# Four more groups of the first feed-forward's input projection and three of four groups of two down-projections as seven block products

### What does this kernel compute?

```python
def swiglu_ffn(h, w_ffn_in, w_ffn_out):          # block 1, D_FF = 2816
    gate, up = jnp.split(h @ w_ffn_in, 2, axis=-1)
    return (jax.nn.silu(gate) * up) @ w_ffn_out
...
def conv_ffn(h, w_up, conv_w, conv_b, w_down):   # block 2, D_FF_2 = 2816
    u = jnp.einsum('bsd,df->bsf', h, w_up)
    up = jnp.pad(u, ((0, 0), (CONV_WIDTH_2 - 1, 0), (0, 0)))
    u = conv_b + sum(conv_w[j] * up[:, j:j + S] for j in range(CONV_WIDTH_2))
    gate, val = u[..., :D_FF_2], u[..., D_FF_2:]
    return jnp.einsum('bsf,fd->bsd', jax.nn.silu(gate) * val, w_down)
...
x = x + jnp.einsum('bsm,md->bsd', mixed, w_out[l])
x = x + conv_ffn(rms_norm(x, ffn_norm_w[l]), w_up[l], conv_w[l], conv_b[l], w_down[l])
```

### What was edited?

- ffn_in0: groups 4 to 7 are folded too (seven products); groups 0 to 3 stay ordinary. The input block sums are now made by VectorE beside groups 0 and 1 of ffn_in0, their last block beside group 4; the modulation columns (`last_column`) stay beside each group. ffn_out0 has no such sums any more, and GpSimd's angles start with it.
- Blocks of the inner dimension are now the even and the odd chunks, not the first and the last four.
- down0 and down1: group 0 stays ordinary, groups 1 to 3 are folded. The differences of input blocks are made pair by pair beside the up groups (`pair_sums`, `pair_lows`), the last block after them (`first_parts`), and block results are added into x by VectorE in halves of 256 columns. Two filler matmuls stand before down0.
- The split of mix_out2's first weights is cut in four pieces after four heads of the attention.
- Buffers and semaphores are moved to make room.

```diff
-FOLDS = ["ffn_in1", "ffn_in2"]
+FOLDS = {"ffn_in0": 4, "ffn_in1": 0, "ffn_in2": 0, "down0": 1, "down1": 1}
...
+T_SUMS, T_PARTS = 8, 4
+PAIR_SUMS, DOWN_SUMS, DOWN_PARTS = 3, 15, 5
...
+        EVEN, ODD = slice(0, 8, 2), slice(1, 8, 2)
+        A11, A12, A21, A22 = ((k, cols) for cols in (slice(0, P), slice(P, 2 * P)) for k in (EVEN, ODD))
...
+        B11, B12, B21, B22 = ((k, cols) for k in (EVEN, ODD) for cols in (slice(0, S // 2), slice(S // 2, S)))
...
             for r, n in enumerate(FFN_PARTS):
-                if r:
-                    folded(st[f"ffn_in{r}"])
-                else:
-                    gemm(st["ffn_in0"], h_hi, h_lo, ready=("made_lo", MADE["pre_ffn"], 0))
+                if r == 0:
+                    gemm(st["ffn_in0"], h_hi, h_lo, ready=("made_lo", MADE["pre_ffn"], 0), steps=(0, 1))
+                    gemm(st["ffn_in0"], h_hi, h_lo, steps=(1, FOLDS["ffn_in0"] // 2))
+                folded(st[f"ffn_in{r}"], *h_parts, T_PARTS)
...
+                stage, ready = st[f"down{r}"], ("mid_lo_done", 8 + FC + PART_AT[r], 0)
+                if r == 0:
+                    for seeded in (5, 6):
+                        keep_busy(bank[seeded], 1)
+                if r < 2:
+                    weights(stage.g0)
+                    first_group(stage, mid_hi, mid_lo, 0, ready)
+                    folded(stage, [mid_hi] + [m_hi[:, k] for k in range(3)], [mid_lo] + [m_lo[:, k] for k in range(3)],
+                           T_PARTS + DOWN_PARTS * (r + 1))
...
+            def fold_seed(stage, g, p, to):
+
+                name = stage.name
+                act.wait_ge(sem["fold_mm"], mm_count[name, g, p])
+                if g - 2 >= FOLDS[name] and not name.startswith("down"):
+                    act.wait_ge(sem["fold_out"], read_count[name, g - 2, 4])
+                else:
+                    act.wait_ge(sem["group_free"], stage.g0 + g - 1)
+                A(region(g, to), region(g, to - 1), ACT.Copy).then_inc(sem["fold_seed"], 1)
 
...
+            def late_high():
+
+                act.wait_ge(sem["tile_done"], 2 * (st["ffn_in0"].g0 + FOLDS["ffn_in0"]))
+                A(block_of(h_hi, B12), t4_f[:, :, :], ACT.Copy).then_inc(sem["t_hi_done"], 1)
...
+            def mix_high(piece):
+
+                two = slice(2 * piece, 2 * piece + 2)
+                if piece == 0:
+                    act.wait_ge(raw_full[0], 16 * (st["mix_out2"].g0 // 2 + 1))
+                    act.wait_ge(sem["tile_done"], 2 * st["mix_out2"].g0 - 2)
+                last = A(w_hi[0][:, two, :], raw[0][:, two, :], ACT.Copy)
+                if piece == 3:
+                    last.then_inc(sem["w_hi_done"], 1)
+
...
+                    if part < 2 and s:
+                        act.wait_ge(sem["t_sum"], T_SUMS + DOWN_SUMS * part + PAIR_SUMS * (i + 1))
+                        pair_of = lambda t: t[:, :, bass.ds(i, 1), :].rearrange("p j a n -> p j (a n)")
+                        A(pair_of(m_hi), pair_of(m_f), ACT.Copy).then_inc(sem["t_hi_done"], 1)
...
+
+                begin = FOLDS[stage.name]
+                for _ in fold_highs(stage, begin):
+                    pass
+                for g in range(begin, stage.n):
+                    final = g == stage.n - 1
+                    highs = iter(()) if final else fold_highs(stage, g + 1)
+                    next(highs, None)
+                    fold_seed(stage, g, 1, 2)
+                    next(highs, None)
+                    if g == begin:
+                        act.wait_ge(sem["t_sum"], T_SUMS + DOWN_SUMS * (part + 1))
+                        act.wait_ge(sem["tile_done"], 2 * (stage.g0 + begin))
+                        A(block_of(mid_hi, B12), m4_f[0][:, :, :], ACT.Copy).then_inc(sem["t_hi_done"], 1)
+                    fold_seed(stage, g, 6, 3)
+                    next(highs, None)
+                    if final:
+                        split_hi(stage.next, 0, 0, 0)
+                    next(highs, None)
...
+            for k in range(FOLDS["ffn_in0"]):
+                def ahead():
+                    if k + 1 < FOLDS["ffn_in0"]:
+                        split_lo(first, k + 1, (k + 1) % 2)
+                    else:
+                        fold_split(first, k + 1)
+                    if k == 0:
+                        fold_input_sums()
+                    elif k == 1:
+                        fold_input_lows()
+                gated(first, 0)(k // 2, k % 2, k, ahead)
...
+            def pair_sums(part, i, c0):
+
+                e, o, base = up_p[0], up_p[1], T_SUMS + DOWN_SUMS * part + PAIR_SUMS * i
+                dve.wait_ge(sem["mid_f"], DC + c0 + 1)
+                tt(m_f[:, 0, i, :], e[:, SIDES[1]], e[:, SIDES[0]], ALU.subtract).then_inc(sem["t_sum"], 1)
+                tt(m_f[:, 2, i, :], o[:, SIDES[1]], e[:, SIDES[1]], ALU.subtract).then_inc(sem["t_sum"], 1)
+                dve.wait_ge(sem["t_sum"], base + 1)
+                tt(m_f[:, 1, i, :], o[:, SIDES[1]], m_f[:, 0, i, :], ALU.subtract).then_inc(sem["t_sum"], 1)
+
+            def pair_lows(part, i):
+
+                dve.wait_ge(sem["t_hi_done"], T_PARTS + DOWN_PARTS * part + i + 1)
+                less(m_lo[:, :, i, :], m_f[:, :, i, :], m_hi[:, :, i, :]).then_inc(sem["t_lo_done"], 1)
+
+            def folded_down(stage, part):
+
+                name, begin = stage.name, FOLDS[stage.name]
+                base = T_SUMS + DOWN_SUMS * part + 4 * PAIR_SUMS
+                f32 = lambda t: t.bitcast(F32)
+
...
+                    return tt(x[:, 2 * g + t, SIDES[side]], x[:, 2 * g + t, SIDES[side]], region(g, r), ALU.add)
+
+                def early_adds(g):
+                    dve.wait_ge(sem["fold_mm"], mm_count[name, g, 5])
+                    dve.wait_ge(sem["fold_seed"], seed_count[name, g, 6])
+                    added(g, 1, 1, 3).then_inc(sem["fold_out"], 1)
+                    added(g, 1, 0, 2)
+                    dve.wait_ge(sem["fold_out"], read_count[name, g, 0])
+                    added(g, 1, 1, 4).then_inc(sem["fold_out"], 1)
+                    dve.wait_ge(sem["fold_mm"], mm_count[name, g, 2])
+                    added(g, 0, 0, 1)
+
+                def late_adds(g):
+                    dve.wait_ge(sem["fold_mm"], mm_count[name, g, 3])
+                    added(g, 0, 1, 3)
+                    arrived(stage, g, 1)
+                    dve.wait_ge(sem["fold_out"], read_count[name, g, 5])
+                    free(stage, g, lambda: added(g, 1, 0, 4))
+
+                def first_parts():
+                    dve.wait_ge(sem["mid_lo_done"], DC + FC + PART_AT[part] + 8)
+                    dve.wait_ge(sem["t_lo_done"], T_PARTS + DOWN_PARTS * part + 4)
+                    tt(m4_f[0][:, :, :], f32(block_of(mid_hi, B21)), f32(block_of(mid_lo, B21)), ALU.add).then_inc(sem["t_sum"], 1)
+                    tt(m4_f[1][:, :, :], f32(m_hi[:, 1]), f32(m_lo[:, 1]), ALU.add).then_inc(sem["t_sum"], 1)
+                    dve.wait_ge(sem["t_sum"], base + 2)
+                    tt(m4_f[0][:, :, :], m4_f[0][:, :, :], m4_f[1][:, :, :], ALU.subtract).then_inc(sem["t_sum"], 1)
+
+                fold_sums(stage, begin)
+                pair_lows(part, 3)
+                fold_lows(stage, begin)
+                fold_last(stage, begin)
+                first_parts()
+                add_to(x, stage)(0, 0, 0, lambda: None)
+                for g in range(begin, stage.n):
+                    final = g == stage.n - 1
+                    if g > begin:
+                        early_adds(g - 1)
+                    if not final:
+                        fold_sums(stage, g + 1)
+                        fold_lows(stage, g + 1)
+                    if g == begin:
+                        dve.wait_ge(sem["t_hi_done"], T_PARTS + DOWN_PARTS * (part + 1))
+                        less(block_of(mid_lo, B12), m4_f[0][:, :, :], block_of(mid_hi, B12)).then_inc(sem["t_lo_done"], 1)
+                    else:
+                        late_adds(g - 1)
+                    if final:
+                        early_adds(g)
+                        split_lo(stage.next, 0, 0)
+                    else:
+                        fold_last(stage, g + 1)
+                late_adds(g)
 
             for r in range(3):
                 if r:
                     split_lo(st[f"up{r}"], 1, 1)
-                run(st[f"up{r}"], conv_gated(st[f"up{r}"], r), early=True)
-                run(st[f"down{r}"], add_to(x, st[f"down{r}"]))
...
             pool.wait_ge(sem["in_rows"], 48)
-            pool.wait_ge(sem["ada_sum"], 6 * DC)
+            pool.wait_ge(sem["tile_done"], 2 * st["ffn_out0"].g0)
             step(nc.gpsimd.tensor_copy(pos_f[:, :], pos_i[:, :]))
             for kind, sin_t, cos_t in (("ret", sin_ret, cos_ret), ("mla", sin_mla, cos_mla)):
+                if kind == "mla":
+                    pool.wait_ge(sem["ada_sum"], 6 * DC)
```

(134 more changed lines are left out.)

243 lines of the change are left out of this document (130 added, 113 removed).

### What does the profiler show before the change?

The page is one execution under the profiler, slowest core; times in us unless marked ns, Lnnn a source line. Parts: engine busy times, 40 slices in busy tenths (PEclk is TensorE's granted clock), DMA queues, the critical chain, the costliest instruction groups (busy, mean ns, idle before and its releaser), DMA issues. The chain is left out here.

```text
span 1400.2 us, 18267 instructions
## 1 busy us (share of the span) xinstructions
PE 1347.5 (96%) x7031; PEld 1142.9 (82%) x7031; DVE 975.5 (70%) x1195; ACT 689.6 (49%) x919; POOL 108.7 (8%) x73
## 2 busy tenths in 40 slices
PE   7999999999889999999999999988999999999997
PEld 5789888877568889988999887778878888888885
DVE  4899988778854499846848758887557745663663
ACT  4333777674454245533545855668355423441442
POOL 0000000011100096000012000000110000000001
PEclk9999999999999999999999999999999999999998
DMA  9444211147543423232252251210223232222221
GB/s 378 184 165 119 77 60 45 30 151 269 196 151 135 142 91 113 99 121 90 84 188 68 69 158 46 68 46 31 81 78 113 90 108 87 106 90 94 88 81 68
DMA packets 27892, 156.09 MB, mean 111 GB/s; under 512 B 3312, under 2 KB 3824, under 8 KB 14640
## 3 DMA queue, kind: packets, MB, share of 16 engines
q1 hardware_dynamic: 27824, 155.17, 31.9%
HBM read 145.98 MB, written 4.19 MB: 107 GB/s over the span
## 5 line engine op out<-in xcount | busy, mean ns | idle before, releaser
L1749 DVE TENSOR_TENSOR w_lo<-raw,w_hi 128x2048 fp32r<-128x2048 f32 (+2 forms) x128 | 253.1, 1977 | 82.2 <-ACT w_hi L1072 68.3
L1072 ACT ACTIVATE w_hi<-raw 128x2048 fp32r<-128x2048 f32 (+2 forms) x89 | 159.9, 1797 | 102.7 <-PE psum L604 62.7
L604 PE MATMUL psum<-h_hi,w_hi 128*128 128x512 f32 x440 | 112.0, 393 | 2.3 <-DVE w_lo L1749 2.1
L604 PE MATMUL psum<-h_hi,w_lo 128*128 128x512 f32 x440 | 110.9, 391 | 0.0
L604 PE MATMUL psum<-h_lo,w_hi 128*128 128x512 f32 x440 | 110.1, 389 | 0.0
L604 PEld LDWEIGHTS psum<-h_hi,w_hi 128*128 128x128 f32 x440 | 81.0, 188 | 20.3 <-DVE w_lo L1749 4.0
L604 PEld LDWEIGHTS psum<-h_lo,w_hi 128*128 128x128 f32 x440 | 82.6, 188 | 17.2
L604 PEld LDWEIGHTS psum<-h_hi,w_lo 128*128 128x128 f32 x440 | 82.0, 188 | 17.0
L604 PE MATMUL psum<-xg_hi,w_hi 128*128 128x512 f32 x336 | 83.0, 389 | 0.0
L604 PE MATMUL psum<-xg_lo,w_hi 128*128 128x512 f32 x336 | 83.0, 389 | 0.0
L604 PE MATMUL psum<-xg_hi,w_lo 128*128 128x512 f32 x336 | 83.0, 389 | 0.0
(11 more groups left out here) (427 smaller groups left out, 2933.1 us busy)
## 6 DMA issues: line engine op xcount, KB each, us to landing
raw<-w_ffn_in SPq DMA_DIRECT2D x22, 1024.0 KB, 4.8
raw<-w_up SPq DMA_DIRECT2D x22, 1024.0 KB, 4.8
ada_first<-ada SPq DMA_DIRECT2D x16, 512.0 KB, 11.0
raw<-w_gate SPq DMA_DIRECT2D x8, 1024.0 KB, 4.9
raw<-w_mix_out SPq DMA_DIRECT2D x8, 1024.0 KB, 4.9
raw<-w_ffn_out SPq DMA_DIRECT2D x8, 1024.0 KB, 4.8
raw<-w_down SPq DMA_DIRECT2D x8, 1024.0 KB, 4.8
ada_mid<-ada SPq DMA_DIRECT2D x11, 512.0 KB, 5.4
```

Of the source, the lines that this page charges most:

```text
L604: last = mm(ps, w[slot][:, k, t * P:(t + 1) * P], part(xv, k0 + k), start=first, stop=final)
L1072: A(w_hi[slot][:, 0:stage.kc, :], raw[slot][:, 0:stage.kc, :], ACT.Copy).then_inc(sem["w_hi_done"], 1)
L1749: return tt(out_lo, full, high.bitcast(F32), ALU.subtract)
```

### How long did it take before?

| | before |
|---|---|
| median of 3 runs | 1401.46 us (1401.24 to 1401.7) |
| profiled execution | 1401.97 us, span 1400.2 us |
| TensorE matmul busy | 1347.5 us (96%) |
| TensorE weight load busy | 1142.9 us (82%) |
| VectorE busy | 975.5 us (70%) |
| ScalarE busy | 689.6 us (49%) |
| GpSimd busy | 108.7 us (8%) |
| mean granted TensorE clock | 0.991 |

### Did it help?

The edit cost 1.2% of the run time.

The kernel with the change takes 1418.34 us (1417.17 to 1421.38), before 1401.53 us: ratio 1.0116, 95% interval 1.0102 to 1.0130, slower by about 17 us. 1399.5 us had been forecast.

A forecast was written before the change was run, and what follows sets the result against it. TensorE was taken to set the time where the change acts. Terms -3 -1 -3 +5.4 +0.5 = -1.1, leaned to -2, gave 1399.5 us, 8 in 10 between 1394 and 1404.

The forecast's parts named there:

- The gain of a folded group, 0.6 to 0.9 us: Any folded group: seven products take 10.2 us against about 10.8 ordinary, giving back 0.6 to 0.9 unless VectorE is late.
- ffn_in0 "should be fed in time", -3: ffn_in0: its newly folded groups get their inputs in time, so the stage gains about 3 us.
- strongest way to the other side: ffn_in0's input sums wait for parked activations, third group's split slips 3 to 4 us, down-projections lose 4 each: 1406.
- Each down stage +2.7: down0 and down1: TensorE's waits outweigh what three folded groups save; each +2.7 us, together +5.4.
- VectorE's chain behind the last up tile: down0 and down1: VectorE's work in order, from gated product to group 2's first low part, ends near 23.4 us.
- 5 to 6 us of waits: down0 and down1: TensorE waits 4 to 5 us for VectorE's chain, and about 1 before.
- 2 to 2.7 saved: down0 and down1: three folded groups save 2 to 2.7 us of TensorE's waits.
- The split of mix_out2's first weights in four pieces, -3: Attention chain before mix_out2: 1.91 and 2.29 us in a row, cut in four, fit gaps of ScalarE and VectorE; -3.
- ffn_in1 -1: ffn_in1: its first groups stop waiting because the input sums leave ffn_out0, where GpSimd runs too; -1 us.

### Why was the prediction wrong?

The change made the kernel slower by 1.16% (1418.34 against 1401.53 us), where 1399.5 us, no clear difference, had been forecast. The main cause is shown: in three stretches VectorE, with new sums and low parts in its program, delivers late, TensorE stands still for 5.7 to 6.2 us each time, and then runs some 4 us at half clock. down0 takes 48.9 us instead of 43.5, down1 49.4 instead of 43.5, ffn_in0 96.7 instead of 90.6. Together that is +17.4 us, and the traces differ by 17.1 (the other stretches, +4.2 and -4.4, cancel). With the two down stages put back alone the kernel was level with the one before (ratio 1.0000, interval 0.9988 to 1.0011) and they took 43.5 us each again; with the input sums of ffn_in0 one group later alone it was 0.30% slower instead of 1.16%. Both figures hold some 3.5 to 3.9 us of the stretch before ffn_in0, which was short in these two kernels (last point below), so the length of the stages is the sharper proof.

- **The gain of a folded group, 0.6 to 0.9 us.** Right: undisturbed it takes 10.08 us against 10.87.
- **ffn_in0 "should be fed in time", -3.** This step failed, by 9 us, and it is the largest miss. The forecast gave no reason for it and no term for a wait. The eight input sums are one block of 9.2 us in VectorE's program order between the split of group 1 and the gating of group 0; ScalarE's high part of group 2 stands behind that gating and behind three input high parts. TensorE waited 6.2 us, lost 1.9 to the half clock and waited 2.1 more in the first folded group, whose PSUM copy stands behind the high parts of group 5 and of the last input block. Moving the sums one group later took 7.5 us from the stage, which then is 1.3 us shorter than before, not 3. The forecast's strongest way to the other side did name a slip of this split by 3 to 4 us, but through the parked activations; their copy was issued at 390.0, 18.8 us before the sums started, and the sums started as soon as VectorE had finished the split of group 1.
- **Each down stage +2.7.** The mechanism, VectorE's chain behind the last up tile, was right and the size wrong: +5.4 and +5.8. The term that was missing is the half clock behind the wait: 4 us at 0.50, which lose 2. The waits themselves had been put at 5 to 6 us (4 to 5, and about 1 before) and came to 5.7 and 5.8, in part by luck: the chain ended 21.8 us after the last up tile and not 23.4, but what it gates is not only group 2's first product. In program order ScalarE's copy for product 5 of group 1 stands behind it too, so TensorE stopped one product sooner. With that copy put first the wait was 3.4 us and each stage 2.0 us shorter. The rest of the miss is in the sum: 5 to 6 us of waits less 2 to 2.7 saved is 3.2 in the middle, and 2.7 was taken.
- **Was it order or work?** Work, for the larger part, as far as the orders that were tried show. With the copy put first the down stages took 46.9 and 47.4 us, with all the orders changed together 47.3 and 47.7, and from there taking 2.4 us of sums from VectorE took 2.39 us from each. VectorE has 40.0 us of work in down0 (18.9 before) where TensorE needs 10.9 + 21 x 1.44 = 41.1, and it was busy 22.2 of the first 22.5 us. The folding of three groups is worth 2.4 us there. Putting group 2's sums before the late block, with the adds out of PSUM left behind it, made it worse, 50.5 us: that order starves another consumer. Whether an order that wasn't tried gains anything over before stays open.
- **The split of mix_out2's first weights in four pieces, -3.** Nearly right in its own place: from the exponentials of the fifth of eight attention heads to mix_out2 it took 26.9 us before and 24.4 with the change, and 24.4 in all six variants too, which is -2.5. Three of the four high parts, 0.5 us each, still stand in the chain. Two things beside it make up the rest of the -2.3 of the whole stretch: TensorE runs at 0.50 for a while in the first heads (+1.4; so in four of the six variants and not in the other two), and 1.2 us less pass between ffn_out2 and the attention, where the variants lie between -1.2 and +0.5, the one with +0.5 having the same program up to there. No run changes the pieces alone.
- **ffn_in1 -1.** It is -1.7, and the one wait of 0.93 us before is gone.
- **Not forecast and not settled: +3.5 us before ffn_in0**, where the change does nothing to the arithmetic. In the traces in which the third of the copies that duplicate the keys lands late (ScalarE's first use at 132.4 to 132.9 us, against 128.6 to 129.8), TensorE waits 2.2 us in the first head, where it waits 0.6 otherwise. The whole wait is there with the change and in two of its variants, 1.7 us of it in a third, and it is not in three others that have the same program up to that point; so it is no property of the edit's work, but what decides it stays open. With the change and in one of the two variants the granted clock fell to 0.50 behind the wait; in the other it stayed at 1.00, and ffn_in0 started 1.8 us sooner. It is also why single differences of total time between these kernels are less sharp than their stage lengths.

### What carries over to other kernels?

Before work is moved from TensorE to a helper engine, the deadline of every item is to be drawn up in the helpers' program order, with each consumer that stands behind it (also the small copies on a third engine); a stage total that fits (40 us of VectorE's work where TensorE needs 41, or 78 of 97) says little if much of the work is due in the first half. A wait of TensorE of some microseconds has to be priced with the half clock that can follow it, here 2 us on 6; where the helper stays the slower one behind it, the next wait shrinks by what the clock costs, and keeping the clock gains little (a down stage took 46.9 us with the clock kept and 47.4 without in one kernel, 47.7 and 47.3 in another). Where the saving is one block product in eight of three groups, 2.4 us, two more sums of 1.2 us on the engine that is late are enough to lose it.

### What did the runs show of the hardware?

- After waits of 5.66, 5.82 and 6.24 us the granted clock was 0.50 or 0.51 (1.2 of 2.4 GHz) for about 4 us and 1.00 again from then on; a product of 12 matmuls then took 2.72 us instead of 1.44. The Trainium skill, "TensorE: Matmul & The Clock Gate", Part 1, says that a monitor of how busy TensorE has been recently sets how many of the clock's pulses pass; the trace agrees, with 0.50 behind these waits.
- The length of the wait alone doesn't decide it. The same wait of 2.2 us in the first attention head of block 1 was followed by a granted clock of 0.50 in two kernels and of 1.00 in a third (2.21, 2.23 and 2.23 us). With the PSUM copy moved, 3.35 us in down0 left the clock at 1.00 and 3.51 us in down1 was followed by 0.56; with all orders changed, 2.62 us was followed by 0.53 and 2.63 us at the same place in down1 by four matmuls in 0.74 us at a clock of 1.00. The waits of 2.1 us in ffn_in0 never lowered it.
- In the folded stretch of ffn_in1 weight loads are busy 80.63 of 80.64 us, and 256-column matmuls run at 120 ns each (80.64 us for 672). One 512-column matmul, which does the work of two of them, takes 227 ns (10.87 us for 48). So seven products in place of eight save 7% here and not 12%.
